# Fewer single transfers at the end of a weight stream: the last 16 units instead of the last 40

## The edit

The stream now has pairs up to unit 263, and singles from unit 264 on. In flight are 4 units up to unit 269 and 3 from unit 270 on; there is no stage with 5. The order of the units, the ring, the bytes and all matmuls stay; `w_pairs` holds 12 transfers more and `w_singles` 24 fewer.

```diff
-SINGLE_FROM = N - 40
+SINGLE_FROM = N - 16
 assert SINGLE_FROM % RAW == 0
 
-FLIGHT = {u: 5 if u < N - 24 else 4 if u < N - 12 else 3 for u in range(SINGLE_FROM, N)}
+FLIGHT = {u: 4 if u < N - 10 else 3 for u in range(SINGLE_FROM, N)}
```

## What the kernel has to compute

```python
xn = rmsnorm(h, g_pre_mix)
z = xn @ w_in + b_in
mq, mk, mv, mi, mf, mo, aq, ak, av, ga, gb = split_sections(z)
ya = norm_per_head(mlstm_chunkwise(mq, mk, mv, mi, log_sigmoid(mf))) * sigmoid(mo)
yb = swa_sink_attention(aq, ak, av, sinks)
y = (sigmoid(ga) * (ya @ w_a) + sigmoid(gb) * (yb @ w_b)) @ w_out
h = h + rmsnorm(y, g_post_mix)
u = causal_conv3(rmsnorm(h, g_pre_ffn) @ w_up) + conv_b
h = h + rmsnorm((gelu(u[..., :D_FF]) * u[..., D_FF:]) @ w_down, g_post_ffn)   # D_FF = 5632
```

## Baseline

| what | value |
| --- | --- |
| time, median of 3 runs | 897.01 us (895.77 to 897.89) |
| profiled execution: its time, and its span on the slowest core | 888.45 us, 886.5 us |
| spans of the 8 cores | 883.0 to 886.5 us |
| TensorE (PE) busy | 721.1 us, 81% |
| weight queue (q1), share of 16 DMA engines' span | 97.7% |
| HBM read | 296.70 MB, 335 GB/s over the span |
| chain that ended last | DMA 54%, PE 42% |
| pairs: x119, 2048 KB each | 30.4 us from issue to landing (median) |
| singles: x41, 1024 KB each | 12.4 us from issue to landing (median) |

### Its profile

The page is one execution under the profiler, slowest core; times in us unless marked ns, Lnnn a source line. Parts: engine busy times, 40 slices in busy tenths (PEclk is TensorE's granted clock), DMA queues, the critical chain, the costliest instruction groups (busy, mean ns, idle before and its releaser), DMA issues.

```text
span 886.5 us, 10963 instructions; the slowest of 8 cores (883.0 to 886.5 us)
## 1 busy us (share of the span) xinstructions
PE 721.1 (81%) x3949; PEld 291.6 (33%) x3949; DVE 179.3 (20%) x498; ACT 90.0 (10%) x227; POOL 7.9 (1%) x27
## 2 busy tenths in 40 slices
PE   2999999999999979777876977877778777667665
PEld 1355555553334335322222322322222222111022
DVE  0331243233101110021112322221222212000001
ACT  3110023110111000020001100000000000000000
POOL 2000000000000000000000000000000000000000
PEclk9999999999999998889898999888899799665555
DMA  9999999999999999999999999999999999999995
GB/s 274 334 342 346 344 343 340 338 335 337 347 345 346 344 339 349 332 344 345 345 340 349 345 344 336 349 348 346 336 348 346 340 342 337 346 338 343 313 335 182
DMA packets 24534, 297.66 MB, mean 336 GB/s; under 512 B 2839, under 2 KB 3292, under 8 KB 3684
## 3 DMA queue, kind: packets, MB, share of 16 engines
q1 hardware_dynamic: 23840, 296.36, 97.7%
q10 hardware_dynamic: 644, 0.61, 0.2%
HBM read 296.70 MB, written 0.26 MB: 335 GB/s over the span
## 4 chain that ended last, share of the span: by engine, by line
DMA 54%; PE 42%; DVE 2%; issue 1%; ACT 1%; SPq 0%; POOL 0%; POOLq 0%; DVEq 0%; ACTq 0%
DMA raw<-w_pairs 39%; PE ps_acc L998 23%; DMA raw<-w_singles 13%; PE ps_fold L1070 3%; PE ps_x L1154 3%; PE ps_x L1127 2%; DMA x_last<-x_token 2%; PE ps_x L1034 2%; PE ps_x L1012 2%; PE ps_x L1009 1%; PE ps_acc L992 1%; PE ps_x L1086 1%; PE ps_x L1168 1%; PE ps_fold L1086 0%; PE ps_acc L1086 0%
## 5 line engine op out<-in xcount | busy, mean ns | idle before, releaser
L998 PE MATMUL ps_acc<-raw,op_x 128*34 128x512 f32 x704 | 183.7, 664 | 57.6 <-DMA raw<-w_pairs 53.2
L998 PE MATMUL ps_acc<-raw,xn 128*34 128x512 f32 x576 | 136.2, 605 | 4.7 <-DMA raw<-w_pairs 3.6
L751 DVE COPY folded_in<-ps_acc 34x512 f32<-34x512 f32 (+2 forms) x59 | 39.9, 676 | 359.4 <-PE ps_acc L998 260.3
L998 PEld LDWEIGHTS ps_acc<-raw,op_x 128*34 128x34 f32 x704 | 43.8, 119 | 169.7 <-issue 168.6
L995 PE MATMUL ps_acc<-raw,g_op 128*32 128x512 f32 x264 | 56.8, 953 | 33.5 <-DMA raw<-w_singles 30.8
L1070 PEld LDWEIGHTS ps_fold<-fold_two,folded_in 128*128 128x128 f32 x416 | 56.8, 212 | 52.4 <-issue 52.2
L544 ACT COPY folded_in<-ps_acc 34x512 f32<-34x512 f32 (+2 forms) x59 | 33.3, 564 | 380.1 <-PE ps_acc L998 281.0
L998 PE MATMUL ps_acc<-raw,op_b 128*34 128x512 f32 x256 | 63.0, 630 | 10.4 <-DMA raw<-w_pairs 10.4
L1070 PE MATMUL ps_fold<-fold_two,folded_in 128*128 128x34 f32 x416 | 62.6, 299 | 1.3 <-DVE folded_in L751 1.3
L998 PEld LDWEIGHTS ps_acc<-raw,xn 128*34 128x34 f32 x576 | 31.0, 113 | 75.0 <-issue 74.0
L998 PE MATMUL ps_acc<-raw,op_a 128*34 128x512 f32 x128 | 32.2, 647 | 11.2 <-DVE op_a L915 6.5
(11 more groups left out here) (218 smaller groups left out, 449.7 us busy)
## 6 DMA issues: line engine op xcount, KB each, us to landing
raw<-w_pairs SPq DMA_DIRECT2D x119, 2048.0 KB, 30.4
raw<-w_singles SPq DMA_DIRECT2D x41, 1024.0 KB, 12.4
x_tok<-x_token SPq DMA_DIRECT2D x2, 1024.0 KB, 10.1
raw<-w_singles SPq DMA_DIRECT2D x2, 512.0 KB, 8.4
x_last<-x_token SPq DMA_DIRECT2D x1, 512.0 KB, 14.7
params<-params ACTq DMA_DIRECT2D x1, 265.0 KB, 7.4
w_gate_in<-w_gate ACTq DMA_DIRECT2D x1, 128.0 KB, 13.2
out<-out_t SPq DMA_DIRECT2D x1, 128.0 KB, 1.7
```

Source lines behind the costliest of these rows:

```text
L751: nc.vector.tensor_copy(folded_in[64:64 + r, n % 2, 0:width], ps_acc[n % 2][64:64 + r, 0:width]).then_inc(evac_down, 1)
L998: last = nc.tensor.matmul(acc[64 * half:64 * half + NQ, :], operand[name][:, k, :], w_k, start=(k < 2), stop=(k >= KT - 2))
```

## Measured

About level: a run takes 0.45% more time than it did.

The change made the kernel slower: 900.93 us against 897.09 us, a ratio of 1.0045 (95% interval 1.0030 to 1.0061), about 4 us. In some executions of every kernel a few cores fell 12 us or more behind the rest; such executions are not compared. The profiled execution took 901.69 us, with a span of 899.4 us on the slowest core (895.4 to 899.4 us over the eight).

What follows compares the result with a forecast made beforehand. The prediction took the weight stream, with DMA engines 93 to 100% busy, to bound the end. Terms of -1.0 and +0.6 us gave about -0.4 us, hence 896.6 us, range 893.5 to 900.0 us.

Steps and rivals of the forecast that it cites:

- the change moves no bytes: Whole stream: bytes unchanged; 24 SP queue waits for a landed unit go (waits total 94 us), not time lost; only rate winnable.
- The sum for the issue order: Steps and stages in flight near the end: -1.0 us won plus 0.6 us lost, about -0.4 us.
- the largest term: Units 256 to 263: run at the pairs' rate instead of that of 4 in flight, winning about 0.8 us.
- The step in flight: Where pairs give way to singles, now straight to 4 in flight: may cost 0.6 us more.
- The strongest way to the other side: End of stream: pairs spread the engines, 16 units can't regather them, two more 1.4 us idle steps, 899.8 us; slower 0.25.

## Afterwards

### Why the prediction was wrong

It said "no change that matters", 896.6 us with a range of 893.5 to 900.0 us; measured were 900.93 us against 897.09 us, 0.45% slower (interval 0.30 to 0.61%).

**The main cause is not in the issue order but in how the weights are stored.** The edit of one constant also made the pair tensor 12 pairs longer (131 instead of 119) and the tensor of singles 24 units shorter. With nothing changed but 12 spare pairs at the end of the pair tensor, which are never read, the kernel before took 890.51 us instead of 886.87 us: 1.0035 (1.0021 to 1.0048). With the old issue order on the tensors of the change it took 890.24 us: 1.0030 (1.0018 to 1.0042). With the new issue order on the old tensors it took 886.93 us: 1.0000 (0.9992 to 1.0009). All five kernels with 131 stored pairs, on two chips at least, lost 0.25 to 0.45%, which speaks against a chance place in HBM of one of them. The 0.10 to 0.15% left up to 1.0045 is within the intervals.

**The step that failed** is "the change moves no bytes", from which the prediction went on to count only waits and steps near the end. The bytes read are indeed the same, 296.70 MB in both. But the 16 DMA engines are busy without a break long before that (share 1.00 from 20 to 700 us), and there the kernel with the spare pairs moved 342.5 GB/s against 343.8 in the new order on the old tensors (means of eight cores); 0.4% of rate over 740 us is about 3 us, more than any term of the sum. The sum had no term for the stretch ahead of the changed transfers. The traces show the loss there: the first matmul on unit 236 (the first of `w_down`), fed by a transfer that no edit touched, starts at 746.1 us with the old tensors in the new order, at 749.8 us with the spare pairs and at 750.3 us with the old order on the new tensors (means of eight cores, one session); from there to the end they take 136.7, 135.7 and 135.4 us. Against the new order on the old tensors the longer pair tensor loses 3.6 to 4.2 us before unit 236 and gives up to 1.3 us back behind it. Most of it grows along the stream: by the DMA packets of the three traces, in the same order, 100 MB had been moved after 296.7, 298.0 and 298.0 us, 200 MB after 587.5, 589.5 and 590.2 us, and 240 MB after 703.6, 706.0 and 706.1 us. Where the other 1.2 to 1.7 us up to unit 236 arise isn't shown. The Trainium skill ("HBM Reference", Specifications) gives an effective 358 GB/s per core when both cores of a pair stream; the 343 GB/s at full DMA share lie 4% under it, which fits a stream bound by bandwidth.

**The sum for the issue order came out near, but not all of its terms did.** It forecast -0.4 us (0.9996) for the new order; that order on the old tensors measured 1.0000 (0.9992 to 1.0009), which is -0.7 to +0.8 us. This leaves the cost of the new step in flight out, since that kernel had only 0.6 us of idle time at the border. And the largest term, 0.8 us won because the units that had gone with 4 in flight would run at the pairs' rate, has no row behind it: in the kernel before the stretch with 4 in flight, 792 to 828 us, ran at 343 GB/s, the pairs at 342 (slowest core).

**The step in flight was mis-sized as idle time, but that is not the main loss.** The prediction gave the border, where pairs give way to singles, 0.6 us more for going straight to 4 in flight. In the mean of the cores the idle time there was 0.3 us before (740 to 760 us) and 3.0 us in the change (820 to 840 us), since the first single waited 22.5 us for a pair with only one more pair queued behind it. With 5 in flight for the first four singles about 1 us was left, yet the kernel stayed at 1.0032 (1.0019 to 1.0044); with no limit on the units in flight there was no idle stretch and it stayed at 1.0025 (1.0015 to 1.0036). The other way round, the kernel before with 4 in flight from its first single on had 0.8 us of idle time there and took 0.9991 (0.9982 to 1.0000).

**The strongest way to the other side had the direction and nearly the time (899.8 us), but the wrong reason.** It let the engines drift apart and the last single wait for the slowest. Idle engines did appear, but at the border, and the last single took 9.7 us on the chain against 9.3 us before. The part behind unit 236 hardly got longer: 136.9 us in the profile of the change, 135.3 us in a second one, 136.3 us in that of the kernel before.

What stays open: whether it is the size of the pair tensor, its place or that of the other tensors that costs rate; no run moved a tensor without changing a size, and addresses aren't in the traces. Nor is it settled how much of the 0.45% belongs to the idle stretch at the border: up to 0.2% by the kernel without limits (1.0025 against 1.0045, with overlapping intervals). The new order on the old tensors doesn't say: where it was measured well (1.0000) it had no more idle time near 830 us than the kernel before (0.6 us), and where it had 2.0 us of it, in an earlier session, only one time can be compared, 891.81 us, which lay above the four of the kernel before beside it (889.58 to 891.05 us). The Trainium skill ("DMA: Bandwidth & Descriptors", Latency and other measured facts) reports rates that depend on the row pitch in HBM and calls its explanation an inference; here the rows of a pair follow each other without gaps before and after the change, and no run here tests that rule.

### What to carry to other kernels

A constant that sets the order of transfers may also set the shapes of the tensors in HBM: list what it changes there, and test the order with the tensors held and the tensors with the order held. In a stream that is bound by DMA over the whole span, compare first how late the two kernels reach a point ahead of the edit; a visible idle stretch at the edit is not the loss until the time behind it has got longer. An unread pad on one tensor is a cheap control.

### What the runs showed of the hardware

Twelve spare pairs (25.2 MB) that are never read, appended to a tensor of 249.6 MB, made the kernel 0.35% slower (890.51 against 886.87 us), with the DMA share at 1.00 from 20 to 700 us. The busy engines moved fewer bytes per second: 342.5 GB/s there in the mean of the cores, against 343.8 in the new order on the old tensors in the same session, 0.4% less; the reason isn't shown. The kernel before itself varied between sessions and chips by more than the effect, from 886.87 to 897.09 us, so only times of one session on one chip can be compared here. And the DMA engines of one core can be far apart: in the change, with one pair queued, they ran dry over 10 us, from 828 to 838 us, on its slowest core.
